# The first four recurrent tiles of the recurrent layer's input product, fed with un-normalised sums and corrected in their banks

## What was changed

XR0 to XR3 read the first block's sums before the layer norm, times gain and pre-norm weight, in place of the normalised operand. Two extra columns carry the weighted gains and offsets themselves. The four banks are then corrected on VectorE by mean, inverse deviation, offset and the RMS root (`fixed_inputs`), ahead of their convolutions. The second norm's sums run on the matrix engine inside these four tiles, behind input tile 5; the throwaway matmuls are gone. GpSimd does all eight centrings of the last layer norm (before: four of them) and four of the eight low halves of the normalised operand. One weight piece's split moves ahead of the norm on ScalarE and VectorE. The order of the tiles behind changes: the second query moves before four small gate products, XR6 between them. Cut to its core:

```diff
@@ -823,7 +830,7 @@
                             if k == order[-1]:
                                 mm.then_inc(tile_done, 1)
 
-            def abreast_raw(name, m, sums):
+            def abreast_raw(name, m, sums, raw_at, n, more=None):
 
                 prod = products[name]
                 for step in prod["steps"][:2]:
@@ -834,11 +841,16 @@
                         for j in step[1]:
                             if k == 0:
                                 bank_free(prod["first"] + j)
-                            mm = tile(name, step, k, j, lambda k: (rx_hi[:, k, :], rx_lo[:, k, :]), S + 2)
+                            mm = tile(name, step, k, j, raw_at, n)
                             if k == KT - 1:
                                 mm.then_inc(tile_done, 1)
                     if k == SUMS_BEHIND:
                         sums()
+                    if more and k == MORE_BEHIND:
+                        more()
+
+            def raw_at(k):
+                return rx_hi[:, k, :], rx_lo[:, k, :]
 
             def half_tile(name, step, k, j, rhs, lo, hi, out):
 
...
@@ -1347,18 +1359,15 @@
 
                 shift, late, finish = layer_norm(f"out1_{l}", 2 * l)
                 product(f"out1_{l}", lambda k: (g_hi[:, k, :], g_lo[:, k, :]), lambda k: pe.wait_ge(x_ready, 8 * (3 * l + 1) + OUT1_ORDER.index(k) + 1), S, shift, late, OUT1_ORDER, pairs=1)
-                abreast_raw(f"up1_{l}", 2 * l, finish)
+                abreast_raw(f"up1_{l}", 2 * l, finish, raw_at, S + 2)
                 product(f"up1_{l}", x_at, operand_ready(3 * l + 2), S, begun=2, ready_at=4)
                 shift, late, finish = layer_norm(f"down1_{l}", 2 * l + 1)
                 product(f"down1_{l}", lambda k: (f1_hi[:, k, :], f1_lo[:, k, :]), lambda k: pe.wait_ge(f_ready, FT1 * l + k + 1), S, shift, late)
-                if l == DEPTH - 1:
-                    finish()
                 return finish
 
             def pre_norm():
 
                 norm = 2 * DEPTH
-                keep_awake(BANK[products["in_g"]["first"]], AWAKE_G)
                 for k in range(KT):
                     pe.wait_ge(sq_ready, squares_of(norm) + k + 1)
                     mm = mean_of(6, sq_all[:, k, :], T, k == 0, k == KT - 1)
...
@@ -1491,20 +1500,28 @@
                             mm = pe.matmul(swa_out(u, r), v_swa[0:kn, k, r], pt_sw[u % 2][0:kn, at:at + heads, :], start=(k == 0), stop=(k == chunks - 1))
                     mm.then_inc(sw_pv, 1)
 
-                abreast("in_g", 2, x_at, operand_ready(6), T, range(KT), AWAKE_G, operand_high(6))
+                abreast_raw("in_g", 3, ln_sums, lambda k: (rg_hi[:, k, :], rg_lo[:, k, :]), T + 2, pre_norm)
                 pe.wait_ge(power_ready, 1)
-                one(GK)
-                one(GV)
+                step = products["in_g"]["steps"][2]
+                await_slot(step[0])
+                for k in range(KT):
+                    operand_ready(6)(k)
+                    for j in step[1]:
+                        if k == 0:
+                            bank_free(first + j)
+                        mm = tile("in_g", step, k, j, x_at, T)
+                        if k == KT - 1:
+                            mm.then_inc(tile_done, 1)
                 one(XR[4])
                 one(XR[5])
                 value_tokens()
                 one(GQ[0])
+                one(GQ[1])
                 for n in LRU_ORDER[0:4]:
                     lru_gate(n)
-                one(GQ[1])
+                one(XR[6])
                 for n in LRU_ORDER[4:8]:
                     lru_gate(n)
-                one(XR[6])
                 one(XR[7])
                 one(GQ[2])
                 one(GQ[3])
...
@@ -1801,6 +1817,12 @@
                 tell(act.activation(dst, log, ACT.Exp, scale=-0.5), root_ready)
             def raw_part(m, which, l, tiles):
 
+                if m == 2 * DEPTH - 1:
+                    if tiles[0] == 0:
+                        tell(act.activation(rg_hi[:, :, T:T + 2], weights_2.rearrange("p c k -> p k c"), ACT.Copy), raw_high)
+                    for k in tiles:
+                        tell(act.activation(rg_hi[:, k, META:T], m_all[:, k, 0:S], ACT.Identity, scale=weights_2[:, 0, k:k + 1]), raw_high)
+                    return
                 if tiles[0] == 0:
                     tell(act.activation(rx_hi[:, :, S:S + 2], par[:, PAR[f"ln{which}_g{l}"]:PAR[f"ln{which}_g{l}"] + 2 * KT].rearrange("p (c k) -> p k c", c=2),
                                         ACT.Copy), raw_high)
...
@@ -2066,11 +2087,12 @@
             def pre_norm(held):
 
                 act.wait_ge(sums_done, 2 * DEPTH + 1)
-                inverse_root(bank(5, 0, T), bank(6, 0, T), eps_rms, root)
+                inverse_root(bank(5, 0, T), bank(6, 0, T), eps_rms, root_2)
+                tell(act.activation(root_2, root_2, ACT.Exp, scale=-0.5))
                 for k in range(KT):
                     act.wait_ge(u_ready, k + 1)
                     tell(act.activation(x_hi[:, k, :], sq_all[:, k, :], ACT.Copy), xh_ready)
-                high_part(held)
+                high_part(held + 1)
 
             def out_product(name, n, weight):
 
@@ -2184,6 +2206,8 @@
 
                 def conv(i):
                     g = first + XR[i]
+                    if i < 4:
+                        act.wait_ge(fixed, 12 + i + 1)
                     done(g)
                     tell(act.activation(xr[:, i, :], bank(BANK[g], 0, T), ACT.Identity, scale=pcol("lru_w", 24 + i), bias=pcol("lru_b", i)), conv_acc)
 
@@ -2242,10 +2266,11 @@
                 tell(act.activation(lnv[:, 16:24], lnv[:, 16:24], ACT.Exp, scale=-1.0))
                 tell.settle()
                 tell(act.activation(lnv[:, 16:24], lnv[:, 16:24], ACT.Ln, bias=1.0), softplus_log)
-                for i in range(4):
-                    conv(i)
-                give(0)
+                conv(0)
+                conv(1)
                 give(1)
+                conv(2)
+                conv(3)
                 evacuate(kv_t[:, 0, :], first + GK, T)
                 evacuate(kv_t[:, 1, :], first + GV, T)
                 act.preload_act_table_set("exp_and_others")
@@ -2257,11 +2282,11 @@
                 tell(act.activation(v_swa[0:16, 2, :], bank(3, 256, 384, slice(0, 16)), ACT.Copy), v_tok_ready)
                 give(3)
                 query(0)
+                query(1)
                 recurrence_gates(0, 4)
-                query(1)
+                conv(6)
                 recurrence_gates(4, 8)
                 give_lru(0)
-                conv(6)
                 decays(0)
                 conv(7)
                 give(4)
...
@@ -2538,6 +2563,21 @@
 
             def raw_low(m, which, l, tiles):
 
+                if m == 2 * DEPTH - 1:
+                    if tiles[0] == 0:
+                        scaled = shaped(flat3(ig)[:, 0:KT * META], KT, META)
+                        tell(dve.tensor_tensor(scaled, h_all[:, :, 0:META], along(par[:, PAR["mix_pre0"]:PAR["mix_pre0"] + KT], META), ALU.mult))
+                        tell.settle()
+                        tell(dve.tensor_copy(rg_hi[:, :, 0:META], scaled))
+                        tell.settle()
+                        tell(dve.tensor_tensor(rg_lo[:, :, 0:META], scaled, rg_hi[:, :, 0:META], ALU.subtract))
+                        dve.wait_ge(raw_high, raw_value(m, -1))
+                        tell(dve.tensor_tensor(rg_lo[:, :, T:T + 2], weights_2.rearrange("p c k -> p k c"), rg_hi[:, :, T:T + 2], ALU.subtract), raw_ready)
+                    for k in tiles:
+                        dve.wait_ge(raw_high, raw_value(m, k))
+                        tell(dve.scalar_tensor_tensor(rg_lo[:, k, META:T], m_all[:, k, 0:S], weights_2[:, 0, k:k + 1], rg_hi[:, k, META:T],
+                                                      ALU.mult, ALU.subtract), raw_ready)
+                    return
                 g = par[:, PAR[f"ln{which}_g{l}"]:PAR[f"ln{which}_g{l}"] + 2 * KT].rearrange("p (c k) -> p k c", c=2)
                 if tiles[0] == 0:
                     dve.wait_ge(raw_high, raw_value(m, -1))
...
@@ -2873,6 +2904,7 @@
 
             def pre_norm(name, held):
 
+                low_part(held)
                 dve.wait_ge(root_ready, 2 * DEPTH + 1)
                 for k in range(KT + 2):
                     if k < KT:
@@ -2880,9 +2912,8 @@
                         normalised(0, name, k, slice(0, T), bank(5, 0, T))
                     if k == 1:
                         tell(dve.tensor_copy(power, bank(6, 0, T)), power_ready)
-                    if k >= 2:
+                    if 2 <= k < 2 + KT // 2:
                         low_u(k - 2)
-                low_part(held)
 
             def out_product(name, n):
 
...
@@ -3051,6 +3082,25 @@
                 def conv(i):
                     taps(xr[:, i, :], first + XR[i], 4, i + 1, lambda tap: pcol("lru_w", tap * 8 + i), T, T)
 
+                def fixed_inputs(i0):
+                    both = range(i0, i0 + 2)
+                    for i in both:
```

(61 more changed lines are left out.)

## The computation

```python
def layer_norm(x, g, b):
    xf = x.astype(jnp.float32)
    mu = jnp.mean(xf, -1, keepdims=True)
    var = jnp.mean(jnp.square(xf - mu), -1, keepdims=True)
    return ((xf - mu) * lax.rsqrt(var + LN_EPS)).astype(x.dtype) * g + b
...
        h = layer_norm(DEEPNORM_ALPHA * h + ff, ln2_g[l], ln2_b[l])
...
def rms_norm(x, w):
    x32 = x.astype(jnp.float32)
    y = x32 * lax.rsqrt(jnp.mean(x32 * x32, axis=-1, keepdims=True) + EPS)
    return (y * w.astype(jnp.float32)).astype(x.dtype)
...
    h = jnp.concatenate([meta, x], axis=1)
...
    proj = u @ w_in
    gate, xr, q, k, v = jnp.split(
        proj, [D_RNN, 2 * D_RNN, 2 * D_RNN + Q_DIM, 2 * D_RNN + Q_DIM + KV_DIM], axis=-1)
    xr = causal_dwconv(xr, conv_w, conv_b)
    y_a = jax.nn.gelu(gate, approximate=True) * rg_lru(xr, w_a, b_a, w_x, b_x, lam)
```

## The kernel as it stood

| what | value |
| --- | --- |
| time, median of 3 runs | 1380.76 us (1380.73 to 1381.12) |
| the profiled execution's own time | 1381.55 us |
| its span | 1379.7 us |
| busy: matrix engine, VectorE, ScalarE, GpSimd (POOL) | 98%, 75%, 64%, 36% |
| last matmul of the first block's last product starts | 596.15 us |
| sums of the last layer norm | 596.26 to 598.34 us |
| matmuls that started from 608 to 619 us | 97 |
| matrix engine busy from 608 to 650 us | 42.0 of 42 us |
| longest single wait of the matrix engine in the span | 1.4 us |

### Profiler output for the unedited kernel

The page is one execution under the profiler, slowest core; times in us unless marked ns, Lnnn a source line. Parts: engine busy times, 40 slices in busy tenths (PEclk is TensorE's granted clock), DMA queues, the critical chain, the costliest instruction groups (busy, mean ns, idle before and its releaser), DMA issues.

```text
span 1379.7 us, 31435 instructions
## 1 busy us (share of the span) xinstructions
PE 1353.6 (98%) x13296; PEld 1160.9 (84%) x13296; DVE 1035.9 (75%) x1463; ACT 879.9 (64%) x1442; POOL 493.1 (36%) x402
## 2 busy tenths in 40 slices
PE   9999999999999999999999999999999999999997
PEld 7778888888788888888778888889888778988887
DVE  5897975569898854568887988756978866898853
ACT  5686765347676863446895755555787888675652
POOL 0143760124146830225210566503114211366610
PEclk9999999999999999999999999999999999999999
DMA  9543566544443656525336465552643334375551
GB/s 367 186 143 134 176 224 212 190 158 155 140 150 138 237 195 213 190 100 170 123 114 223 145 220 186 170 193 93 224 144 123 108 123 146 131 252 207 199 168 32
DMA packets 37020, 234.64 MB, mean 170 GB/s; under 512 B 4752, under 2 KB 7824, under 8 KB 10384
## 3 DMA queue, kind: packets, MB, share of 16 engines
q1 hardware_dynamic: 36880, 232.63, 49.0%
HBM read 231.57 MB, written 1.05 MB: 169 GB/s over the span
## 4 chain that ended last, share of the span: by engine, by line
PE 75%; DVE 14%; ACT 6%; issue 2%; POOL 1%; DMA 1%; ACTq 0%; SPq 0%; DVEq 0%; POOLq 0%
PE psum L744 22%; PE psum L746 21%; PE psum L745 21%; DVE low L2511 5%; PE psum L848 1%; PE psum L850 1%; PE psum L849 1%; PE psum L969 1%; ACT high L1768 1%; ACT m L2219 1%; PE psum L973 1%; DMA raw<-stream 1%; POOL h L3412 1%; POOL m L3410 1%; DVE arena L2666 1%
## 5 line engine op out<-in xcount | busy, mean ns | idle before, releaser
L2511 DVE SCALAR_TENSOR_TENSOR low<-raw,high 128x2048 f16<-128x2048 f32 (+5 forms) x247 | 518.3, 2105 | 180.4 <-ACT high L1768 179.7
L744 PE MATMUL psum<-u,high 128*128 128x256 f16 (+2 forms) x1924 | 529.8, 275 | 2.2 <-ACT arena L1754 1.4
L746 PE MATMUL psum<-u,low 128*128 128x256 f16 (+2 forms) x1924 | 529.5, 275 | 0.0
L745 PE MATMUL psum<-u,high 128*128 128x256 f16 (+2 forms) x1924 | 529.5, 275 | 0.0
L1768 ACT ACTIVATE high<-raw 128x2048 f16<-128x2048 f32 (+4 forms) x248 | 418.3, 1690 | 120.4 <-PE psum L746 88.6
L744 PE MATMUL psum<-arena,high 128*128 128x256 f16 (+3 forms) x1208 | 331.0, 274 | 1.8 <-DVE arena L3109 1.4
L746 PE MATMUL psum<-arena,low 128*128 128x256 f16 (+3 forms) x1208 | 330.9, 274 | 0.0
L745 PE MATMUL psum<-arena,high 128*128 128x256 f16 (+3 forms) x1208 | 330.9, 274 | 0.0
L744 PEld LDWEIGHTS psum<-u,high 128*128 128x128 f16 x1924 | 188.1, 98 | 34.4 <-issue 4.9
L745 PEld LDWEIGHTS psum<-u,high 128*128 128x128 f16 x1924 | 188.3, 98 | 27.9 <-issue 0.7
L746 PEld LDWEIGHTS psum<-u,low 128*128 128x128 f16 x1924 | 188.2, 98 | 27.4
(11 more groups left out here) (381 smaller groups left out, 1904.9 us busy)
## 6 DMA issues: line engine op xcount, KB each, us to landing
raw<-stream SPq DMA_DIRECT2D x206, 1024.0 KB, 4.8
raw<-stream SPq DMA_DIRECT2D x8, 768.0 KB, 4.3
raw<-stream SPq DMA_DIRECT2D x5, 512.0 KB, 3.9
raw<-stream SPq DMA_DIRECT2D x2, 896.0 KB, 4.5
con<-consts SPq DMA_DIRECT2D x1, 1437.0 KB, 12.3
h<-x_t SPq DMA_DIRECT2D x2, 512.0 KB, 5.7
raw<-stream SPq DMA_DIRECT2D x2, 448.0 KB, 5.2
misc<-small SPq DMA_DIRECT2D x1, 512.0 KB, 14.4
```

The source lines that it names most:

```text
L744: pe.matmul(out, w_hi, x[0], start=start, stop=False)
L745: pe.matmul(out, w_hi, x[1], start=False, stop=False)
L746: return pe.matmul(out, w_lo, x[0], start=False, stop=stop)
L2511: tell(dve.scalar_tensor_tensor(low[:, at:at + w], raw[:, off:off + w], W_SCALE, high[:, at:at + w], ALU.mult, ALU.subtract), split_ready ...
```

## Expected

The prediction took VectorE's queue up to the first bank's taps as the bound: the matrix engine gains about 5 us, waits some 8, starts the fifth tile 3 us late, and 3 to 4 us reach the end: 1384.2 us, range 1380.8 to 1388.0.

## Measured

The kernel needs nearly the same time, 0.37% more.

The changed kernel takes 1386.04 us, median of 6 runs (1385.32 to 1387.9), beside 1381.11 us for the kernel before (6 runs): 4.9 us slower, ratio 1.0037 with a 95% interval of 1.0024 to 1.0050. The profiled execution took 1386.19 us with a span of 1384.4 us; the span before was 1379.7 us. Busy shares are the same to one per cent, so they do not show where the loss lies; the timelines do. One execution of the kernel before, on another chip, took 1410.73 us at a granted clock of 0.948 and is left out of every comparison.

What follows compares the result with a forecast made beforehand.

Steps and rivals of the forecast that it cites:

- The sums of the second norm: Sums among the four raw tiles: 596.4 + 1.8 + 6 x 1.4 + 3.9 = 610.5 us, some 4.6 us later than before.
- normalising: VectorE's second normalisation: claimed to start 4.6 us later than its 606.78, at 611.4 us.
- The wait for the softplus: On VectorE, after normalising and ahead of the corrections: behind ScalarE's work, claimed to end near 619 us.
- Two corrections of two banks: VectorE's passes after the softplus wait: about 3.1 us each, at 0.43 to 0.48 us a pass.
- The first bank: Bank of the first recurrent tile: free at about 628 us, after corrections, a 1.2 us low part and 1.5 us taps.
- 97 matmuls in 11 us: Matrix engine's pace before the change, 0.115 us each: the four tiles, then keys and values, end near 624.9 us.
- the 1.2 us of the low part: One 1024-wide VectorE pass between the corrections and the three taps, counted at 1.2 us.
- the fifth tile's bank: The fifth recurrent tile writes the first's bank: matrix engine waits some 8 us, starts it 3 us late.
- The delay: Lateness behind the fifth recurrent tile: claimed to stay at 3 to 4 us and reach the end.
- The first query's weights: Made after three more convolutions: claimed to keep the delay at 3 to 4 us.
- slack: Behind the first query's weights: none seen, so the 3 to 4 us delay reaches the end.
- The strongest way to a faster kernel: Softplus wait vanishes, VectorE's passes overlap, attention chain absorbs the rest: 1377.8 us; chance of faster 0.12.

## Looking back

### Why the prediction was right, and which term it lacked

The forecast was slower, 1384.2 us in a range of 1380.8 to 1388.0; measured were 1386.04 us beside 1381.11. The main cause of the measured outcome is the one it named: between the second normalisation and the first convolution, VectorE's queue became longer and started later than the matrix engine's, so the matrix engine, 5.6 us ahead after the key and value tiles, waited 8.22 us and began the fifth recurrent tile 2.8 us late. Leaving out the correction passes alone, 5.6 us of that queue, brought the time from 1386.04 to 1379.12 us, below the kernel before. Starting the same corrections 4.1 us earlier (counted from the end of the last product) by moving other work, with all of them kept, brought it to 1380.91 us, level with the kernel before (ratio 1.0002, 0.9993 to 1.0011).

Point by point:

- The sums of the second norm were forecast to end at 610.5 us and normalising to begin at 611.4; the trace has 610.3 and 611.28. The wait for the softplus was forecast to end near 619 and ends at 618.6 to 619.0. Two corrections of two banks were put at 3.1 us each and take 2.92. The first bank was forecast free at 628 and is free at 627.7; the wait at 8 us and is 8.2. Two readings under these sums were loose without harm: 97 matmuls in 11 us are 0.113 us each and not 0.115, and count four throwaway ones (the pitch in the rows is 0.116); and the 1.2 us of the low part are not in the row named, which adds a piece of 1,024 columns to one of 2,048 (it takes 1.22). For the two ends of the range, 1380.8 and 1388.0, no sum was given.
- That the fifth tile's bank belongs to the first tile was told as the reason of the wait. The chain is right, but the bank is not what matters: with banks of their own for the fifth and sixth tile, the time was 1386.55 us, and the matrix engine waited 7.08 us for the fourth tile's taps, whose bank the value tokens write, and 1.24 us for the first query's weights instead. The cause is VectorE's queue, behind which the taps and the weights both stand.
- The delay was forecast to stay at 3 to 4 us behind the fifth tile and was 4.4 us from there to the first attention scores, 655.53 us against 651.09. The fifth tile's own lateness is 2.8 us of it. The rest is the term that the sum lacked, the clock. The matrix engine's granted clock fell from 1.00 to 0.50 during the 8.22 us of wait, and 14 matmuls ran at 0.227 instead of 0.116 us a start: 1.6 us. With throwaway matmuls in that wait, and nothing else changed, the clock stayed at 1.00 and the time was 1384.62 us, 1.4 us less and within 0.4 us of the forecast of 1384.2. The Trainium skill (TensorE: Matmul & The Clock Gate, Part 1) states two levels, 1.2 and 2.4 GHz, and the two pitches agree with them: 272 columns at these clocks would take 0.227 and 0.113 us, an estimate from the page's figures.
- The first query's weights were said to hold the delay at 3 to 4 us. In the changed kernel they were ready at 634.20 us, and the matrix engine, slowed, came for them at 635.26, so they bound nothing. With the clock kept up they did bind: 0.48 us.
- Nothing behind was said to have slack. The 4.4 us at the scores are still 4.7 us in the span (1384.4 against 1379.7), and in the changed kernel and six variants of it the span, counted from the end of the last product, moved with the scores within 0.3 us, so this holds. The new order of the later tiles costs nothing that shows: from the turning of the value tokens to the first scores it takes 20.60 us before (630.49 to 651.09) and 20.60 after (634.93 to 655.53).
- The strongest way to a faster kernel was a vanished softplus wait, overlapped passes and an attention chain that absorbs the rest, 1377.8 us, a figure without a sum. With the softplus worked out early (and the second normalisation multiplied by other weight columns, which changes no work) the time was 1382.95 us, not faster than the kernel before (1381.7 us on that chip): one wait less brought the first scores 2.2 us forward, and the attention chain absorbed nothing of the 2.2 us that were left.

The sums of the second norm end 4.5 us later than before, and VectorE's queue starts from them. Moved behind input tile 2 instead of 5 they ended 3.0 us earlier, counted from the last product's evacuation, but the last normalising pass ended only 1.7 us earlier and the fifth tile started only 1.5 us earlier (29.8 us behind that evacuation instead of 31.2). Between lies GpSimd, which now does all eight centrings and finishes the offsets that normalising needs at 613.9 us: with the sums moved, VectorE waited for it twice, 0.22 and 0.40 us. What GpSimd costs apart from the rest was not tried.

### What to carry to other kernels

When filler or idle time of the matrix engine is taken away by correcting results afterwards, add up the queue of the engine that does the correcting, up to the first thing that the matrix engine needs from it; here the gain ended where that queue was longer. A bank or a semaphore named by a wait is the place where a late engine shows, and here giving the waiter another bank only moved the wait (1386.55 against 1386.04 us). Small work that depends on nothing in a stage, such as the eight passes of the softplus, belongs ahead of the stage; here moving it brought the first attention scores 2.2 us forward and, with the sums also earlier, made up the whole loss.

### What the runs showed of the hardware that had not been expected

The clock. In the profiled executions a wait of 2.65 us (corrections left out) left the matrix engine's granted clock at 1.00; waits of 3.83 (sums and softplus moved ahead), 5.61 (softplus alone), 6.45 (sums alone), 7.08 (own banks for the fifth and sixth tile) and 8.22 us (the changed kernel) were followed by matmuls at 0.227 us a start. How many were slow did not follow the length of the wait: 14 after 8.22 us, 21 after 6.45 us. The granted clock by microsecond shows why. It stood at 0.50 from about 624.3 to 631.1 us in the changed kernel and from about 624.0 to 630.8 us with the sums moved, equally long; the matmuls came back at 627.73 us in the one and already at 625.81 us in the other, so more of them fell into the slow stretch.

Executions of one kernel differ too. Of the eleven with sums and softplus moved ahead, the three with a mean granted clock of 0.999 took 1380.15 to 1380.51 us and the four with 0.996 took 1381.75 to 1382.45 us. With the corrections left out the five at 0.997 took 1379.31 to 1380.22 us and the five above it 1378.38 to 1378.94 us, so that the one trace with a wait of 2.65 us does not speak for all of them. What sets the difference was not tried. The Trainium skill (TensorE: Matmul & The Clock Gate, Why this matters for your kernels) advises against idle gaps between bursts of matmuls, as the clock then falls back to half; the waits of 3.83 us and more agree.

Small passes of VectorE beside GpSimd. Three passes of VectorE on 8, 16 and 2 columns took 0.31 us in the kernel before. With the sums behind input tile 2 they stood beside GpSimd's four low halves; the timeline of both engines in that kernel:

```profile
614.31 2.37 DVE L3172 TENSOR_SCALAR lnv<-par 128x8 f32<-128x8 f32 x3
```

```profile
613.83 2.67 POOL L3511 TENSOR_TENSOR u<-sq,u 128x272 f16<-128x272 f32 x4
```

One of the three took 2.22 us and ended at about 616.5 us, when GpSimd's four passes ended. In the changed kernel one of the three took 0.70 us beside the same four GpSimd passes, so how long such a pass is held is not settled. It cost the corrections little: ScalarE's part of the softplus, for which they also wait, ended at 616.4 us in the one kernel and 618.5 us in the other. The Trainium skill (GPSIMD Engine Reference, 1. Specifications) states that GpSimd shares its interfaces to SBUF with VectorE, with contention when VectorE's instruction runs in a 2-port perf mode or has two inputs from SBUF. The rows agree with a contention, GpSimd's four passes taking 2.67 us here and 2.71 us in the changed kernel; that these small passes run in such a mode is not shown.
